# Retention layer: two events for the value and gate products, other places for border loads and state casts, and another first order in head 0

## The diff under test

Six things, all in the retention layer. (1) `r_vg` counts the value and the gate product apart; ACT copies `VB` at the first and takes the silu at the second; PE waits for `r_vb` ahead of the next value product and for `r_gt` ahead of the next gate product. (2) GpSimd issues the next head's `Wv` when chunk 15's value product is done, and `Wg` when its gate product is. (3) SyncE waits for the landing of the next head's `Wg` before it issues that head's second state load; the store `r_p` stands behind it in the same queue. (4) ACT casts sample state s + 1 in chunk s, behind the evacuation of chunk s + 1's products, where it cast state s ahead of it. (5) Head 0 takes the products of chunk 0 ahead of the sample scores. (6) DVE's wait for the fourth gain vector moves from ahead of all of retention to chunk 11 of head 3, its first use.

```diff
@@ ret_pool, s == 14
-                g.wait_ge(*E.r_vg(h, 15))
                 for i in range(2):
+                    g.wait_ge(*E.r_vg(h, 15, i))
                     load_vg(k, h + 1, i) if h < 3 else w1_load(k, 1, 1 + i)
@@ ret_sp
             elif h < 3:
+                if s == 15:
+                    sp.wait_ge(*E.rw_in[3](h + 1))
                 st_load(h + 1, s - 14)
@@ ret_pe, vg
-            pe.wait_ge(*(E.r_gt(h, g - 1) if g else E.r_rot(h, 0, 1, 1)))
+            pe.wait_ge(*(E.r_vb(h, g - 1) if g else E.r_rot(h, 0, 1, 1)))
         for i, w in enumerate((k.Wv, k.Wg)):
...
+                last.then_inc(*E.r_vg.up(h, g, i))
                 continue
+            if i == 1 and g:
+                pe.wait_ge(*E.r_gt(h, g - 1))
             for kc in range(8):
...
+            last.then_inc(*E.r_vg.up(h, g, i))
...
-        last.then_inc(*E.r_vg.up(h, g))
@@ ret_pe, head loop
         vg(h, S_CHUNK)
-        scores(h, S_CHUNK)
-        vg(h, 0)
+        if h:
+            scores(h, S_CHUNK)
+            vg(h, 0)
+        else:
+            vg(h, 0)
+            scores(h, S_CHUNK)
         scores(h, 0)
@@ ret_act, vg_evac (vg_evac_s in the same way)
-        act.wait_ge(*E.r_vg(h, s))
+        act.wait_ge(*E.r_vg(h, s, 0))
...
         act.copy(out=k.VB[s % 2][:], in_=k.ps[0]).then_inc(*E.r_vb.up(h, s))
+        act.wait_ge(*E.r_vg(h, s, 1))
         act.activation(out=k.GT[s % 2][:], in_=k.ps[1], func=AF.Silu).then_inc(*E.r_gt.up(h, s))
@@ ret_act, head loop
     for h in range(4):
+        sample_cast(h, 0)
         vg_evac_s(h)
         vg_evac(h, 0)
         for s in range(16):
             square(h, s)
             state_cast(h, s)
-            sample_cast(h, s)
...
             if s < 15:
                 vg_evac(h, s + 1)
+                sample_cast(h, s + 1)
             og_evac(h, s)
@@ ret_dve
             if h == 3 and s == 11:
+                v.wait_ge(*E.gn_in(3))
...
@@ dve_program
-    v.wait_ge(*E.gn_in(3))
     ret_dve(k)
```

More of the change, by code:

```diff
@@ L1805, in vg @@
                 for kc in range(8):
-                    for i in range(2):
-                        last = pe.matmul(k.ps[bank][NS * i:NS * i + NS, 0:256], lhsT=k.HQ[:, kc, c0:c0 + n], rhs=w[:, kc, 256 * i:256 * i + 256],
-                                         start=(kc == 0), stop=(kc == 7))
+                    for half in range(2):
+                        last = pe.matmul(k.ps[bank][NS * half:NS * half + NS, 0:256], lhsT=k.HQ[:, kc, c0:c0 + n],
+                                         rhs=w[:, kc, 256 * half:256 * half + 256], start=(kc == 0), stop=(kc == 7))
+                last.then_inc(*E.r_vg.up(h, g, i))
                 continue
+            if i == 1 and g:
+                pe.wait_ge(*E.r_gt(h, g - 1))
             for kc in range(8):
                 last = pe.matmul(k.ps[bank][0:n, :], lhsT=k.HQ[:, kc, c0:c0 + n], rhs=w[:, kc, :], start=(kc == 0), stop=(kc == 7))
+            last.then_inc(*E.r_vg.up(h, g, i))
             if i == 0:
@@ L1984, in vg_evac @@
         act.copy(out=k.VB[s % 2][:], in_=k.ps[0]).then_inc(*E.r_vb.up(h, s))
+        act.wait_ge(*E.r_vg(h, s, 1))
         act.activation(out=k.GT[s % 2][:], in_=k.ps[1], func=AF.Silu).then_inc(*E.r_gt.up(h, s))
     def vg_evac_s(h):
-        act.wait_ge(*E.r_vg(h, S_CHUNK))
+        act.wait_ge(*E.r_vg(h, S_CHUNK, 0))
         if h:
@@ L1994, in vg_evac_s @@
         last.then_inc(*E.r_vb.up(h, S_CHUNK))
+        act.wait_ge(*E.r_vg(h, S_CHUNK, 1))
         for i in range(2):
@@ L2519, in retention_events @@
     E.r_rot = Event(nc, "r_rot", [(h, ti, w, p) for h, ti, w in htw for p in range(2)], after=E.p_sqq)
-    E.r_vg = Event(nc, "r_vg", hg, after=E.p_kv)
+    E.r_vg = Event(nc, "r_vg", [x + (i,) for x in hg for i in range(2)], after=E.p_kv)
     E.r_vb = Event(nc, "r_vb", hg, after=E.p_vo)
```

## What the kernel has to compute

```python
def retention_chunked(q, k, v, state0):        # chunks of 128 prompt tokens; 4 for samples
    def step(S, inp):
        qc, kc, vc = inp
        att = einsum('bihd,bjhd->bhij', qc, kc) * decay_mask
        o = einsum('bhij,bjhe->bihe', att, vc) + einsum('bihd,bhde->bihe', qc * q_decay, S)
        S = chunk_decay * S + einsum('bjhd,bjhe->bhde', kc * k_decay, vc)
        return S, o
    ...
def retention_mixer(h, state0, pos, w_in, w_out):
    q, k, v, g = split(h @ w_in)               # 4 heads: key 256, value and gate 512
    q = rotate(q, pos); k = rotate(k, pos) / 16
    o, S = retention_chunked(q, k, v, state0)
    return (_rms(o) * silu(g)) @ w_out, S
```

## The kernel as it stood

| what | value |
| --- | --- |
| time, median of 3 runs | 2670.12 us |
| the profiled execution's own time / its span | 2669.74 / 2668.7 us |
| spans of the 8 cores | 2650.0 to 2668.7 us |
| PE / DVE / ACT busy over the span | 84% / 66% / 46% |
| `Wg<-w_ret_in` on the chain of waits | 3 pieces, 24.60, 24.09 and 24.27 us |
| first border, 1640 to 1700 us: issue to landing, median | Wv 14.4, Wg 24.6, state load 9.8, r_p store 12.9 us |
| the same stretch: busy share of the DMA engines, 1665 to 1690 us | 9 tenths or more in nearly every slice |
| 1524 to 1685 us (head 0's chunks): PE busy | 151.74 of 161.00 us |
| 1691 to 1860 us (head 1): PE / DVE / ACT busy | 153.75 / 120.10 / 72.00 of 169.00 us |

### Profiler output for the unedited kernel

The page is one execution under the profiler, slowest core; times in us unless marked ns, Lnnn a source line. Parts: engine busy times, 40 slices in busy tenths (PEclk is TensorE's granted clock), DMA queues, the critical chain, the costliest instruction groups (busy, mean ns, idle before and its releaser), DMA issues.

```text
span 2668.7 us, 47410 instructions; the slowest of 8 cores (2650.0 to 2668.7 us)
## 1 busy us (share of the span) xinstructions
PE 2236.3 (84%) x14614; PEld 1137.5 (43%) x14844; DVE 1765.2 (66%) x3168; ACT 1221.2 (46%) x1872; POOL 552.7 (21%) x1045
## 2 busy tenths in 40 slices
PE   4985434666777789999999799898998989999999
PEld 3543312434444444444444344443444434444444
DVE  2778898878766543556666777676776764665557
ACT  1756787878877724311112544343443446111220
POOL 1542354322333300000000223222222230000000
PEclk9996655868889899999999999999999999999999
DMA  7312311333344382222233035648356363112203
GB/s 136 125 49 67 84 24 29 68 58 59 68 72 80 64 198 51 32 33 33 32 48 70 17 119 143 142 131 178 113 135 156 118 144 64 32 32 36 45 1 131
DMA packets 114898, 214.64 MB, mean 80 GB/s; under 512 B 8832, under 2 KB 47232, under 8 KB 114656
## 3 DMA queue, kind: packets, MB, share of 16 engines
q0 software_dynamic: 57536, 98.36, 22.4%
q1 hardware_dynamic: 57120, 113.23, 13.2%
HBM read 252.37 MB, written 49.17 MB: 113 GB/s over the span
## 4 chain that ended last, share of the span: by engine, by line
PE 64%; issue 10%; DVE 10%; ACT 7%; DMA 5%; POOL 3%; DVEq 0%; another core or an unknown queue 0%; ACTq 0%; POOLq 0%; SPq 0%
PE psall L1445 17%; PE psall L1471 16%; PE psall L1811 7%; PE psall L1781 3%; PE psall L1915 3%; DMA Wg<-w_ret_in 3%; PE psall L1336 2%; PE psall L388 2%; ACT junk L966 2%; PE psall L738 1%; PE psall L761 1%; ACT pT L927 1%; PE psall L739 1%; DMA Win<-w_att_in 1%; DVE junk L1138 1%
## 5 line engine op out<-in xcount | busy, mean ns | idle before, releaser
L1445 PE MATMUL psall<-HQ,W 128*128 128x512 bf16 (+1 forms) x2507 | 458.8, 342 | 3.7 <-issue 0.7
L1471 PE MATMUL psall<-W,U 128*128 128x512 bf16 (+1 forms) x2133 | 459.6, 379 | 2.3
L1565 DVE SCALAR_TENSOR_TENSOR x<-psall,nrs,x 128x512 f32<-128x512 f32 (+1 forms) x544 | 405.0, 750 | 54.6 <-PE psall L1471 3.8
L1509 ACT ACTIVATE R<-psall 128x512 bf16<-128x512 f32 (+1 forms) x320 | 161.1, 521 | 610.0 <-PE psall L1445 608.9
L1544 DVE TENSOR_TENSOR U<-R 128x512 bf16<-128x512 bf16 (+1 forms) x320 | 116.2, 378 | 334.8 <-ACT R L1509 334.8
L1445 PEld LDWEIGHTS psall<-HQ,W 128*128 128x128 bf16 x2560 | 216.7, 98 | 249.1 <-issue 9.6
L1471 PEld LDWEIGHTS psall<-W,U 128*128 128x128 bf16 (+1 forms) x2176 | 204.6, 98 | 245.4 <-issue 7.2
L1138 DVE TENSOR_SCALAR_CACHE_REDUCE junk<-acc,b_mid 128x640 bf16<-128x640 f32 (+6 forms) x168 | 237.3, 1412 | 19.3 <-DVE b_mid L1151 0.2
L966 ACT ACTIVATE junk<-acc,b_mid 128x768 bf16<-128x768 f32 (+6 forms) x168 | 228.6, 1361 | 28.8 <-POOL b_mid L1021 24.0
L761 PE MATMUL psall<-Vall,pT 128*128 128x129 bf16 x1088 | 98.9, 241 | 77.7 <-ACT pT L927 54.3
L927 ACT ACTIVATE pT<-psall 128x1024 bf16<-128x1024 f32 (+1 forms) x144 | 139.5, 972 | 46.2 <-PE psall L739 31.3
(11 more groups left out here) (292 smaller groups left out, 3604.0 us busy)
## 6 DMA issues: line engine op xcount, KB each, us to landing
stb<-st_in SPq DMA_DIRECT2D x64, 512.0 KB, 4.8
r_s<-stb SPq DMA_DIRECT2D x64, 512.0 KB, 3.6
W<-w_mlp_in POOLq DMA_DIRECT2D x16, 1024.0 KB, 14.9
W<-w_mlp_out POOLq DMA_DIRECT2D x16, 1024.0 KB, 10.7
xs<-x_p SPq DMA_DIRECT2D x16, 512.0 KB, 4.7
x<-x_p SPq DMA_DIRECT2D x16, 512.0 KB, 9.5
RT<-rot SPq DMA_DIRECT2D x16, 512.0 KB, 6.6
y_p<-x SPq DMA_DIRECT2D x16, 512.0 KB, 2.7
```

Source lines behind the costliest of these rows:

```text
L1445: last = pe.matmul(k.ps[u % 4][:, 0:n], lhsT=k.W1[w1_slot(l, fg)][:, kc, ffc * 128:(ffc + 1) * 128], rhs=k.HQ[:, kc, t0:t0 + n], start=(kc ...
L1471: return pe.matmul(k.ps[4 + (fg * 34 + c * 2 + half) % 4][out_part(c, half), :], lhsT=k.U[fg % 2][:, j, cols(c)], rhs=k.W2[fg % 3][:, j, h ...
L1509: act.activation(out=k.R[u % 2][:, 0:n], in_=k.ps[u % 4][:, 0:n], func=AF.Relu).then_inc(*E.u_r.up(l, fg, ffc, ti))
L1565: v.scalar_tensor_tensor(out=half_of(k, c, half), in0=k.ps[4 + u % 4][out_part(c, half), :], scalar=k.nrs[0:n, c:c + 1], in1=half_of(k, c, ...
```

## On the chip

The edit hardly moved the run time (-0.42%).

The changed kernel takes 2660.26 us (median of 9 runs) against 2671.32 us: a ratio of 0.9958, 95% interval 0.9946 to 0.997, 11 us faster where 28 us were forecast. A time is the median of all runs of a kernel, while a ratio and its interval leave out the runs in which one die showed a lower clock. The profiled execution took 2661.45 us. The cores gained more than the time did: their mean span fell from 2661.9 to 2646.6 us (-15.3), the slowest core's only from 2668.7 to 2660.4 us (core 0 before, core 3 after).

What follows compares the result with a forecast made beforehand. PE was taken to bound retention (busy for 94% of head 0's chunks), its few waits winnable: 2670 - 16 (borders) - 8 (head 0) - 5 (chunks) + 1 (late store) = 2642 us, 8 in 10 for 2630 to 2656 us.

Steps and rivals of the forecast that it cites:

- The borders: Three head borders, where PE waits for Wg: landing at about 1685 instead of 1690.6 us wins 5.3 us each, 16 in all.
- The start of head 0: Head 0: 3.5 us from the gain load, 4 us from taking chunk 0's products during the sample-score wait; together 8 us.
- Inside the chunks: Within retention's chunks, 6.6 and 5.0 us of PE waits are attacked; other waits lie close behind, so 5 us counted.
- the split event and the earlier cast: Two parts of the change inside the chunks, attacking 6.6 and 5.0 us of waits, counted together as 5 us.
- The late store of the final state: Store r_p leaves behind Wg; DVE's first state copy of the next head perhaps 3 us late; 1 us charged in all.
- The strongest way to the other side: At borders, r_p and state load land over 10 us later, DVE falls behind, each border loses 6 us: about 2675 us.

## Review

### Why the prediction was wrong

The kernel became 0.42% faster (ratio 0.9958, interval 0.9946 to 0.997; 2671.3 to 2660.3 us), and 28 us had been forecast, 2642 us in a range of 2630 to 2656 us. Main cause of the outcome: holding back and re-ordering the loads at the head borders, moving the gain wait and the smaller gains won about 24 us in the mean of the cores, but the casts of one sample state in each of heads 0 to 2, three in all, now stood ahead of data that were still loading. They cost 8.6 us in the mean of the cores and more on the slowest. With only those three casts put back where they had been, the kernel took 2644.9 us against 2668.7 us, ratio 0.9913 (0.9893 to 0.9932).

- **The borders: 16 us were forecast, 15.9 us came.** The claim was that the next head's gate weights Wg, landing about 5 us sooner, leave DVE's rotation as the next limit. The stretches from the sample chunk to chunk 1 shrank by 15.9 us over three borders. Wg landed 23 us behind chunk 15's value products instead of 29 us, and at the first border of the slowest core PE waited 0.24 us for it where it had waited 5.85 us. Right in mechanism and in size. The split of the credit was not: some 4 us of the earlier landing were put down to holding the state load and the store back, nearly 2 us to the earlier issue of the value weights. With SyncE's wait taken out and all casts back, Wg still landed at about 26.5 us, so each part moves it by some 3 us, and the hold's share meets the rotation and yields 1.7 us a border, ahead of what the late store takes back. That extra transfers beside it slow a load agrees with the Trainium skill, "DMA: Bandwidth & Descriptors", section "Issuing engines are not separate DMA queues": issues of different engines run on the same 16 DMA engines and interleave.
- **The start of head 0: 8 us were forecast, 6.5 us came.** The reading that the load of a gain vector and not PE held the first rotation was right: the stretch ahead of head 0's sample products went from 431.0 us to 427.1 us, and back to 431.0 us with DVE's wait for that load put back. Taking chunk 0's products ahead of the sample scores won 3.9 us and gave back 1.3 us one chunk on, 2.6 us where 4 us were counted.
- **Inside the chunks: 5 us were forecast, 2.5 us came.** The 5 us stood for the waits that the split event and the earlier cast attack. PE's waits for the copied value product `VB`, 6.6 to 8.9 us a core, all but vanished (0.5 us at most), but the chunks they stood in kept their lengths to 0.2 us, three of one head apart. The state update behind them waits for DVE's `stb`, the update of a sample state, instead, 42 waits of at most 0.3 us and 9.7 us together, where there had been 18 and 3.6 us on the same core. Of the 5.0 us of waits for the cast `S0B`, 3.2 us was one wait in the last chunk of head 3, and it is 3.2 us long in the changed kernel too, put down to DVE's `OG`: moving the cast could not shorten it. The 2.5 us came from three stretches of head 2, and they came with the early casts alone as well as with all else but them; why these were long was not settled. Neither the split event nor the new order in head 0 was run alone; their shares are read from the stretches.
- **The late store of the final state: 1 us was charged, 1.1 us came.** The store of half a megabyte, now issued behind the landing of Wg, lands 2 to 4 us later than before, and the stretch from chunk 1 to chunk 2 grew by 1.1 us over the three heads behind a border; without the hold it was back at its old length.
- **The step that failed: the early cast was taken for pure gain.** The prediction counted "the split event and the earlier cast" together at 5 us, by the waits of the cast's readers, and had no term for the cast's own wait for its data. The load of state 14 takes 6.5 to 12.1 us in heads 0 to 2, beside the loads of the next head's query and key weights and of the rotation vectors. The trace of the kernel before already showed it: there the load took 6.3 to 11.6 us, and on core 0, which has the 11.6 us, the cast waited 1.51 us for it in its old place. A whole chunk earlier it waited 2.2 to 7.9 us in each of heads 0 to 2 on every core, ahead of an evacuation (`OGT`, the turned gate output) that PE needed. On the slowest core the cast's wait was 7.38 us and PE's gap 5.3 us, and PE came out of that gap at the lower clock, 3.57 us for eight matmuls that take 1.89 us. From chunk 14 to chunk 15 the stretches grew from 9.7 us to 13.3, 12.3 and 12.2 us, which gives the 8.6 us. With all casts back in their old places they were 9.7 us again, and with the early casts alone in the kernel before they were 14.4, 12.2 and 11.7 us.
- **From the mean to the time.** The time is that of the slowest core. The new wait depends on when transfers land: in head 0 it made the stretch from chunk 14 to chunk 15 1.3 to 7.3 us longer from core to core, where the old stretch was 9.7 us on all. The slowest core had 6.8 us of it and was also the last to reach retention (its sample products began at 1513.6 us, the other cores' at 1500.3 to 1511.8 us). So the mean of the cores fell by 15.3 us and the time by 11 us. That this spread, and not chance in what lies ahead of retention, makes the whole of the difference is argued, not shown; with all casts back and the rest kept, the mean and the time both lay 24 us below the kernel before.

The strongest way to the other side that the prediction named, the late store throwing DVE back, did not happen: the 1.1 us above are 0.4 us a border.

### What to carry to other kernels

When an operation that waits for a transfer is moved ahead in an engine's in-order queue, look up that transfer's landing in the busiest stretch, not its median, and see what stands behind it in the queue. Here 61 of 64 moved casts neither won nor lost, and three cost a third of the gain. When a load is given the DMA engines for itself, what it wins ends at the next limit of the engine that it feeds: read that limit from the trace first. A wait that goes is not time won until the next wait behind it is read: PE's waits for `VB` went, and its waits for `stb` grew from 3.6 to 9.7 us. Lay the stretches between fixed points of the program side by side for all cores; gains and losses that cancel in the time stand apart there.

### What the runs showed of the hardware

Half a megabyte of state takes 4.8 to 5.3 us to land as a median over the kernel, and 11.8 us on one core (6.5 to 12.1 us over all) when a rotation load and two weight loads with a cast run beside it. Delaying two transfers of half a megabyte brought a one-megabyte weight load home 3.3 us sooner. After 5.3 us of idleness PE worked at a mean granted clock of 0.57 for the next 6 us, which by the rows (3.57 and 2.75 us where 1.89 us each are usual) cost 2.5 us on top of the gap; the border's gap of 5.85 us was followed by 0.50 over 3.3 us in the kernel before.
